# A hybrid retention and RG-LRU layer: another order of VectorE's work, rotation in the other buffer, four shared q/k tiles

**Profiler page.** One profiled execution on the slowest core, in us unless ns is written; L12 is line 12 of the kernel. 1 busy time (PEld: TensorE's weight loads), 2 busy tenths in 40 slices (PEclk: granted clock), 3 DMA queues, 4 the chain that ended last, 5 costly groups with the idle time before them and its releaser, 6 DMA issues.

```text
span 2697.0 us, 46882 instructions; the slowest of 8 cores (2667.9 to 2697.0 us)
## 1 busy us (share of the span) xinstructions
PE 2420.5 (90%) x11520; PEld 1123.2 (42%) x11520; DVE 1915.3 (71%) x3346; ACT 1719.0 (64%) x2329; POOL 1744.9 (65%) x1938
## 2 busy tenths in 40 slices
PE   1568777999999999999999999999999999999987
PEld 0223333444444444444444444444444444444433
DVE  1385654868778686877878787887868787786753
ACT  1295562767848585775848676685858678584851
POOL 2466555667676767767676766767676666766553
PEclk9779998999999999999999999999999999999998
DMA  9995897676776767776786767777686777777564
GB/s 196 188 212 139 200 242 184 203 249 205 247 204 205 229 195 238 217 246 202 215 227 203 236 204 254 215 229 210 196 242 206 240 207 248 205 211 216 176 175 155
DMA packets 399656, 571.23 MB, mean 212 GB/s; under 512 B 225312, under 2 KB 241696, under 8 KB 381984
## 3 DMA queue, kind: packets, MB, share of 16 engines
q1 hardware_dynamic: 391184, 546.73, 68.1%
q0 software_dynamic: 8208, 21.50, 5.2%
HBM read 434.42 MB, written 104.86 MB: 200 GB/s over the span
## 4 chain that ended last, share of the span: by engine, by line
PE 55%; DMA 14%; issue 10%; POOL 9%; DVE 6%; ACT 4%; SPq 1%; POOLq 0%; DVEq 0%; ACTq 0%
PE pb L530 7%; PE pb L564 7%; PE pb L571 7%; PE pb L485 7%; PE pb L557 6%; PE pb L536 5%; PE pb L580 5%; PE pb L551 4%; DMA qkT<-qkr 4%; DMA wss<-rs 3%; DMA rscr<-rB 2%; PE pb L477 2%; POOL rA L900 2%; DVE rA L804 2%; POOL qkr L898 2%
## 5 line engine op out<-in xcount | busy, mean ns | idle before, releaser
L835 DVE TENSOR_TENSOR_SCAN ti<-av,carry,ta 128x512 f32<-128x512 f32 x128 | 258.7, 2021 | 196.2 <-POOL ta L951 196.1
L923 POOL TENSOR_TENSOR rB<-rA,ob 128x512 bf16<-128x512 f32 x128 | 163.5, 1277 | 266.8 <-DVE rA L804 266.8
L815 DVE SCALAR_TENSOR_TENSOR xc<-pb,dq,xc 128x511 f32<-128x511 f32 (+2 forms) x384 | 286.8, 747 | 37.9 <-ACT xc L636 7.8
L485 PE MATMUL pb<-rt,hT 128*128 128x512 bf16 x1024 | 252.1, 391 | 49.9 <-DVE ob L840 49.8
L469 PE MATMUL pb<-rt,hT 128*128 128x512 bf16 x1024 | 230.4, 386 | 68.9 <-DMA hT<-hb 68.9
L580 PE MATMUL pb<-rt,mrg 128*128 128x512 bf16 x1024 | 240.0, 386 | 46.6 <-ACT vb L614 20.6
L609 ACT CAST qkr<-rA 128x512 bf16<-128x512 f32 x64 | 39.5, 618 | 375.9 <-POOL rA L900 349.0
L564 PE MATMUL pb<-retT,rs 128*128 128x512 bf16 x1024 | 245.2, 383 | 19.4 <-DMA rs<-ws 16.9
L551 PE MATMUL pb<-hT,rs 128*128 128x512 bf16 x1024 | 243.2, 381 | 8.4 <-DMA rs<-ws 6.9
L571 PE MATMUL pb<-lruT,rs 128*128 128x512 bf16 x1024 | 244.0, 381 | 5.2 <-DMA rs<-ws 3.3
L557 PE MATMUL pb<-hT,rs 128*128 128x512 bf16 x1024 | 241.9, 379 | 4.7 <-DMA rs<-ws 1.9
(11 more groups left out here) (101 smaller groups left out, 5339.2 us busy)
## 6 DMA issues: line engine op xcount, KB each, us to landing
rs<-wss SPq DMA_DIRECT2D x720, 256.0 KB, 4.1
rt<-wts SPq DMA_DIRECT2D x120, 1024.0 KB, 6.7
xb<-x SPq DMA_DIRECT2D x64, 512.0 KB, 5.1
hscr<-xb SPq DMA_DIRECT2D x64, 512.0 KB, 3.4
ob<-hscr SPq DMA_DIRECT2D x64, 512.0 KB, 6.6
out<-ob SPq DMA_DIRECT2D x64, 512.0 KB, 3.5
rscr<-rB SPq DMA_DIRECT2D x128, 128.0 KB, 3.8
rs<-ws POOLq DMA_DIRECT2D x48, 256.0 KB, 6.8
```

The costliest lines, as they stand in the source:

```text
L485: i = e.matmul(to, hT[m % 3][:, kc, s * 128:(s + 1) * 128], w[:, kc * 512:(kc + 1) * 512], start=(kc == 0), stop=(kc == 7))
L815: e.scalar_tensor_tensor(xc[p][:, n:512], x[:, 0:512 - n], Q(w, c), xc[p][:, n:512], ALU.mult, ALU.add).then_inc(d_cv, 1)
L835: e.tensor_tensor_scan(ti[p][:], av[p][:], ta[p][:], carry[:, c:c + 1], ALU.mult, ALU.add).then_inc(d_sn, 1)
```

**Timings so far.**

- time, median of 3 runs: 2712.29 us (2708.11 to 2712.87)
- profiled execution, its own time: 2698.56 us
- its span on the slowest core: 2697.0 us
- mean granted clock of the cores: 0.972 to 0.979
- TensorE busy: 2420.5 us (90%)
- VectorE busy: 1915.3 us (71%)
- GpSimd busy: 1744.9 us (65%)
- ScalarE busy: 1719.0 us (64%)
- TensorE busy in the stretch 2000 to 2160 us: 153.55 of 160 us, granted clock 1.00
- scan, VectorE line 835: 128 times, mean 2021 ns

**Computes.**

```python
h = layer_norm(x, ln_in_g, ln_in_b)                      # (8, 8192, 1024) float32
q, k, v, g_ret, x_lru, g_lru, m_ret, m_lru = jnp.split(h @ w_in, offsets, axis=-1)
qr, kr = rotary(q), rotary(k)                            # 4 heads x 128
ret = chunk_retention(qr, kr, v)                         # state S <- gamma^C S + k^T v
ret = head_group_norm(ret, ret_gn_g, ret_gn_b)
ret_branch = (silu(g_ret) * ret) @ w_ret_proj
xc = causal_depthwise_conv(x_lru, conv_w, conv_b)        # 4 taps
r, i = sigmoid(xc @ w_a + b_a), sigmoid(xc @ w_x + b_x)  # 8 blocks of 128
a = exp(-8 * r * softplus(-lam))
hl = scan(h_t = a_t * h_{t-1} + sqrt(1 - a_t^2) * i_t * xc_t)
lru_branch = (silu(g_lru) * hl) @ w_lru_proj
merged = sigmoid(m_ret + b0) * ret_branch + sigmoid(m_lru + b1) * lru_branch
out = layer_norm(ALPHA * h + merged @ w_out, ln_out_g, ln_out_b)
```

**Patch.** The plan times of `scan`, `lru`, `fix`, `o_n`, `o_b` and `r_sv` are moved, which changes the order on VectorE in a block to `state`, `taps`, `d_p`, `mask`, `d_q`, `o_st`, `er`, `o_n`, `el`, `scan`, and on GpSimd puts `em` (the merge sum) ahead of `lru`. The second rotary product of tile s goes to rB[1 - p] in place of rB[p], and the very first rotation of a macro tile waits for less. The tiles for the transposes, two for q and two for k, become four that q and k of the same s share, with a semaphore for each.

```diff
--- before.py
+++ after.py
@@ -101,8 +101,8 @@
     p.put(te + 4.5, "d_q", m, c)
     p.put(te + 4.6, "t_sq", m, c)
     p.put(te + 6.5, "drive", m, c)
-    p.put(te + 8.0, "scan", m, c)
-    p.put(te + 10.0, "lru", m, c)
+    p.put(te + 11.9, "scan", m, c)
+    p.put(te + 13.5, "lru", m, c)
 
 
 def branch_gate(p, m, c):
@@ -119,7 +119,7 @@
             p.put(t0 + at, "h_ld", y, s)
     if cur:
         p.put(t0 - 20.0, "r_ld", i)
-        p.put(t0 + 12.0, "fix", i)
+        p.put(t0 + 24.0, "fix", i)
     if 0 <= i - 1 < nm:
         p.put(t0 + (24.0 if cur else 5.0), "rett", i - 1)
         gates(p, i - 1, 7)
@@ -163,9 +163,9 @@
         te = p.pe(0.9, "o", i, j)
         p.put(te + 0.1, "sb", i, j)
         p.put(te + 0.15, "o_st", i, j)
-        p.put(te + 3.9, "o_n", i, j)
-        p.put(te + 5.0, "o_b", i, j)
-        p.put(te + 9.0, "r_sv", i, j)
+        p.put(te + 5.6, "o_n", i, j)
+        p.put(te + 6.6, "o_b", i, j)
+        p.put(te + 9.5, "r_sv", i, j)
     if old:
         te = p.pe(ITEM_US, "ml", e, j)
         p.put(te + 0.1, "t_ml", e, j)
@@ -319,7 +319,7 @@
         rot = T("rot_sb", [128, NS * 192], F32)
         rA = [T("rA%d" % i, [128, 512], F32) for i in range(2)]
         rB = [T("rB%d" % i, [128, 512], F32) for i in range(2)]
-        qkr = [[T("qkr%d%d" % (u, i), [128, 512], BF16) for i in range(2)] for u in range(2)]
+        qkr = [T("qkr%d" % i, [128, 512], BF16) for i in range(NS)]
         qkT = T("qkT", [128, 8, TM], BF16)
         kdec = T("kdec", [128, NS, 512], BF16)
         vb = T("vb", [128, NS, 1024], BF16)
@@ -371,7 +371,7 @@
         a_st, a_mv, a_h1, a_re, a_rs, a_n, a_h, a_hb = [Sem("a_" + n) for n in ("st", "mv", "h1", "re", "rs", "n", "h", "hb")]
         r_in = Sem("r_in")
         b_mm, b_t, b_q, b_k, b_kc, b_kd, b_vm, b_v = [Sem("b_" + n) for n in ("mm", "t", "q", "k", "kc", "kd", "vm", "v")]
-        b_T = [[Sem("b_T%d%d" % (u, i)) for i in range(2)] for u in range(2)]
+        b_T = [[Sem("b_T%d%d" % (u, i)) for i in range(NS)] for u in range(2)]
         c_sc, c_mask, c_kv, c_s, c_sb, c_o, c_st, c_mv, c_u, c_re, c_rs, c_n, c_rg = [
             Sem("c_" + n) for n in ("sc", "mask", "kv", "s", "sb", "o", "st", "mv", "u", "re", "rs", "n", "rg")]
         r_sv = [Sem("r_sv%d" % i) for i in range(2)]
@@ -489,7 +489,7 @@
                     c = m * 8 + t[2]
                     to = bank(t, c_mask, c + 1)
                     for u in range(2):
-                        q.wait_ge(b_T[u][s % 2], 16 * (m * 2 + s // 2 + 1))
+                        q.wait_ge(b_T[u][s], 16 * (m + 1))
                     for hl in range(2):
                         hh = hp * 2 + hl
                         i = e.matmul(to[:, hl * 128:(hl + 1) * 128], qkT[:, 4 + hh, s * 128:(s + 1) * 128],
@@ -605,8 +605,8 @@
                     s = t[2]
                     n = m * 4 + s
                     q.wait_ge(b_k, n + 1)
-                    q.wait_ge(b_T[1][s % 2], 16 * (m * 2 + s // 2))
-                    e.copy(qkr[1][s % 2][:], rA[s % 2][:]).then_inc(b_kc, 1)
+                    q.wait_ge(b_T[0][s], 16 * (m + 1))
+                    e.copy(qkr[s][:], rA[s % 2][:]).then_inc(b_kc, 1)
                 elif k == "vcopy":
                     vh, s = t[2], t[3]
                     q.wait_ge(b_vm, m * 8 + vh * 4 + s + 1)
@@ -730,9 +730,13 @@
                     n, p = m * 8 + u * 4 + s, s % 2
                     q.wait_ge(b_mm, n + 1)
                     q.wait_ge(r_in, 16 * (m + 1))
-                    q.wait_ge(c_rg, 8 * m)
-                    q.wait_ge(r_sv[0], 64 * m)
-                    q.wait_ge(r_sv[1], 64 * m)
+                    if u == 0 and s == 0:
+                        if m:
+                            q.wait_ge(c_rg, 8 * m - 1)
+                    else:
+                        q.wait_ge(c_rg, 8 * m)
+                        q.wait_ge(r_sv[0], 64 * m)
+                        q.wait_ge(r_sv[1], 64 * m)
                     if u == 0:
                         q.wait_ge(b_kd, m * 4)
                         q.wait_ge(b_kc, m * 4)
@@ -743,7 +747,7 @@
                         q.wait_ge(b_kc, m * 4 + s - 1)
                     p4 = src("qk", m, u, s).rearrange("p (h two d) -> p h two d", h=4, two=2)
                     a4 = rA[p][:].rearrange("p (h two d) -> p h two d", h=4, two=2)
-                    b4 = rB[p][:].rearrange("p (h two d) -> p h two d", h=4, two=2)
+                    b4 = rB[1 - p][:].rearrange("p (h two d) -> p h two d", h=4, two=2)
                     cosb = rot[:, s * 192:s * 192 + 64].unsqueeze(1).unsqueeze(1).to_broadcast([128, 4, 2, 64])
                     sinb = rot[:, s * 192 + 64:s * 192 + 192].rearrange("p (two d) -> p two d", two=2).unsqueeze(1).to_broadcast([128, 4, 2, 64])
                     e.tensor_tensor(a4, p4, cosb, ALU.mult)
@@ -894,10 +898,10 @@
                     n, p = m * 4 + s, s % 2
                     q.wait_ge(b_t, m * 8 + u * 4 + s + 1)
                     if u == 0:
-                        q.wait_ge(b_T[0][p], 16 * (m * 2 + s // 2))
-                        e.tensor_tensor(qkr[0][p][:], rA[p][:], rB[p][:], ALU.add).then_inc(b_q, 1)
+                        q.wait_ge(b_T[1][s], 16 * m)
+                        e.tensor_tensor(qkr[s][:], rA[p][:], rB[1 - p][:], ALU.add).then_inc(b_q, 1)
                     else:
-                        e.tensor_tensor(rA[p][:], rA[p][:], rB[p][:], ALU.add).then_inc(b_k, 1)
+                        e.tensor_tensor(rA[p][:], rA[p][:], rB[1 - p][:], ALU.add).then_inc(b_k, 1)
                         q.wait_ge(k_small, 16)
                         q.wait_ge(b_k, n + 1)
                         q.wait_ge(c_kv, (m - 1) * 8 + 4 + s + 1)
@@ -1020,7 +1024,7 @@
                     u, s = t[2], t[3]
                     q.wait_ge((b_q, b_kc)[u], m * 4 + s + 1)
                     q.wait_ge(c_o, 8 * m)
-                    e.dma_start_transpose(out=qkT[:, u * 4:u * 4 + 4, s * 128:(s + 1) * 128], in_=qkr[u][s % 2][:]).then_inc(b_T[u][s % 2], 16)
+                    e.dma_start_transpose(out=qkT[:, u * 4:u * 4 + 4, s * 128:(s + 1) * 128], in_=qkr[s][:]).then_inc(b_T[u][s], 16)
                 elif k == "r_sv":
                     hp, s = t[2] // 4, t[2] % 4
                     c = m * 8 + t[2]
```

**Estimate beforehand.** TensorE was taken to bound the steady part. From 2712.3 us, less 37 for the g waits, less 5 for the macro tile start, plus about 5 for waits on other banks: 2675 us, range 2654 to 2700.

**After the run.** Change in run time: -1.5%.

The kernel after takes 2669.16 us (median of 4 runs, 2662.04 to 2672.54), the kernel before beside it 2710.2 us (2700.23 to 2712.87): a ratio of 0.9852, interval 0.9819 to 0.9885. The profiled executions are 2672.54 us and 2698.56 us, 26 us apart, so the traces show about two thirds of the timed difference. On the chip of the first four experiments one die ran at a lower granted clock in nearly every execution, so those four are compared by the median span of the cores 4 to 7 (the median over the executions in which these cores had a mean clock above 0.95); the kernel before has 2683.0 us there.

A forecast was written before the change was run, and what follows sets the result against it.

The forecast's parts named there:

- a term of 37 us: g matmuls' PSUM bank, freed earlier by the first merge product: saves about three quarters of 49.8 us of TensorE waits.
- one of 5 us: Macro tile start: first rotation without the store wait, fewer transpose waits; mostly off TensorE's path, saves 5 us.
- The waits that appear on other banks: TensorE's new waits on PSUM banks other than that of g: adds about 5 us.
- The price: VectorE's scan, now beside GpSimd's merge sum, takes 3.28 us instead of 1.28 us, behind both bank releases.
- The filled idle of 196.1 us: VectorE's idle before each scan, waiting for GpSimd's drive, 107 waits: most filled, part eaten by the stretched scan.
- VectorE falling behind in the blocks with the input norm: Stretched scan delays state update and taps by 2 us; TensorE may pay, ending near 2735 us; slower given 0.06.

The follow-up runs named there:

- the first four experiments: On the kernel before: block order alone, ratio 1.020; scan and follower behind the first merge product, 1.017. On the kernel after: old block order, 0.9865; later input-norm cast, 0.984.

**Why the prediction was right in its time and wrong in its reason.**

The kernel went from 2710.2 to 2669.16 us; 2675 us was forecast, with a range of 2654 to 2700. Direction and size held, but they came from another place than the forecast had them: a term of 37 us gave some 11 us and one of 5 us gave 24 us. That the sum came within 6 us of the time is luck.

- **The main cause** is the start of each macro tile, its q, k, v and output projections. The tiles for the transposes, the other rotation buffer and the later history operations, with the old block order, gave a ratio to before of 0.9816 (0.9774 to 0.9858) where the whole change beside it gave 0.9834. This first half of a macro tile fell from 43.38 us to 41.55 us, its length without any stall: 24 us over the 13 steady macro tiles. With these parts alone the fourth of the 16 macro tiles also started 13.5 us sooner (564.1 against 577.6 us, traces of two chips); with the block order added it started at 582.5 us. In the kernel before, a chain of work ended late: store of the retention output, first rotation, q sums held up by transposes, small operations of the convolution history and of the next input norm on GpSimd, k sums, k cast on ScalarE. So ScalarE copied v late, and the output matmuls waited for the bank of v: 20.6 us in 12 waits.
- **The step that failed first** was to count this start as mostly off TensorE's path and to give it 5 us. It measured 13 x 1.83 = 24 us in the steady part alone. The wait of 20.6 us stood in TensorE's waits of before and was not followed back.
- **The largest term failed too**: that the retention merge product, put ahead of scan and affine on VectorE, frees the bank of the g matmuls early and returns 37 of their 49.8 us of waits. The wait did vanish, but the steady blocks became only 0.89 us shorter each macro tile, 11 us in all. With that order alone, on the old start, the cores 4 to 7 took a median of 2736.9 us against 2683.0 us: the blocks were 0.7 us shorter, but the first half was 3.0 us longer and the opening 20 us. In one start read from the trace the last retention store and the moved GpSimd work fall into the chain above; with the scan and its follower moved and the store left in place the first half was 1.6 us longer. So what was to bring the gain is a loss by itself, and beside the mended start it is worth too little to be told from nothing.
- **The waits that appear on other banks** were put at 5 us. After, the ml matmuls waited 23.6 + 9.4 = 33.0 us for ScalarE's gate tanh's. With the cast of the input norm put behind these tanh's that wait was gone, but the matmuls of the next gate waited 20.0 us for their weights, and the blocks were 109.3 us instead of 109.9 us. What bounds them in the end stays open.
- **The price was put on the wrong instruction.** The forecast had the scan stretched by GpSimd; its mean fell from 2021 to 1899 ns. The retention affine, which now runs while GpSimd makes the drive, went from 478 to 1097 ns, and GpSimd's merge sum from 1278 to 1995 ns. VectorE's busy time rose by 164 us. The filled idle of 196.1 us was spent on that for the most part. The Trainium skill, page "SBUF — State Buffer", section "Who interferes with whom", states that a VectorE instruction with two SBUF inputs contends with a GpSimd instruction that reads SBUF, and that one with at most one SBUF input, outside VectorE's 2-port modes, does not. The trace agrees: the merge products, which have one input in PSUM, stayed at 680 and 683 ns (680 both before).
- **VectorE falling behind in the blocks with the input norm**, so that the state update and the taps come late, was named as the way to a slower kernel, at some 1 us in half of 128 blocks. Between 600 and 2400 us core 4's TensorE has no wait for the taps. What came instead went through ScalarE: the waits of ml for the gate tanh's, 14 of each, about once a macro tile, up to 1.8 us. They did not outweigh the rest.

**What to carry to other kernels.**

Cut the steady trace into its stages and compare each with its length without stalls before pricing a wait: a wait of 49.8 us was worth 11 us, since other waits stood close behind it, and one of 20.6 us marked a stage that gave 24 us. Follow a matmul's wait for a bank back through every engine that works in order; any of the three links of this chain, shortened alone, gave most of the stage's gain (43.4 to between 41.9 and 42.2 us), so parts must not be added up. A later place for an instruction must also be checked at the end of the tile, where it runs into the next tile's chain.

**What was not expected of the hardware.**

Which of two instructions is stretched when VectorE and GpSimd run side by side depends on the order they meet in. In one block of the kernel after, the pair of affines took 3.75 us beside GpSimd's drive (1.27 us) and its sum of the input norm (2.53 us); in the kernel before, where GpSimd stood waiting for them, they took 0.85 us. The scan, which was the long one before, took 3.28 us beside such a sum and 1.28 us beside an idle GpSimd, and 2.02 to 2.09 us in three blocks of its new place, where it is the merge sum starting behind it that is long (2.19 us, against a mean of 1.28 us before). Two such meetings after, core 4:

```profile
1321.56 1.27 POOL L955 TENSOR_TENSOR ta<-ta,ti 128x512 f32<-128x512 f32 x1
1321.85 3.75 DVE L808 SCALAR_TENSOR_TENSOR rA<-rA,grs,gB 128x256 f32<-128x256 f32 x2
...
1326.12 2.09 DVE L839 TENSOR_TENSOR_SCAN ti<-av,carry,ta 128x512 f32<-128x512 f32 x1
...
1327.09 2.19 POOL L970 TENSOR_TENSOR mrg<-ob 128x512 bf16<-128x512 f32 x1
```

The affines started behind the drive, the merge sum behind the scan, and these are the long ones. The counts of core 4 agree. Of the 256 affines after, the 140 that started while a GpSimd instruction ran took 1.61 us on average, the 102 that met none 0.48 us, and the 14 during which one started behind them also 0.48 us. Of the 128 scans before, the 58 that started while one ran took 2.88 us, the 69 that met none 1.28 us.
